# The convolution's input projection in three fp32r passes of high and low parts, in place of plain fp32

**Profiler page.** The page is one execution under the profiler, slowest core; times in us unless marked ns, Lnnn a source line. Parts: engine busy times, 40 slices in busy tenths (PEclk is TensorE's granted clock), DMA queues, the critical chain, the costliest instruction groups (busy, mean ns, idle before and its releaser), DMA issues.

```text
span 733.1 us, 11249 instructions; the slowest of 8 cores (730.6 to 733.1 us)
## 1 busy us (share of the span) xinstructions
PE 722.2 (99%) x4342; PEld 657.8 (90%) x4342; DVE 608.7 (83%) x846; ACT 411.4 (56%) x573; POOL 40.4 (6%) x53
## 2 busy tenths in 40 slices
PE   8999999999999999999999999999999999999996
PEld 6789999999999999999999998999887776778885
DVE  4977889788878887888788989799569879799996
ACT  3544645563356325642564444552367886788885
POOL 0011011001100110011000000000000000000000
PEclk9999999999999999999999999999999999999999
DMA  8775775676567656865694764893229999999992
GB/s 252 212 144 113 204 161 126 172 183 148 126 175 191 145 117 173 203 146 117 169 218 111 207 209 150 230 322 115 73 54 317 326 343 313 326 325 318 334 319 73
DMA packets 48317, 145.84 MB, mean 199 GB/s; under 512 B 4616, under 2 KB 4744, under 8 KB 48008
## 3 DMA queue, kind: packets, MB, share of 16 engines
q1 hardware_dynamic: 38448, 111.95, 48.6%
q0 software_dynamic: 6480, 23.60, 18.1%
q10 hardware_dynamic: 3336, 9.59, 4.4%
HBM read 144.59 MB, written 3.15 MB: 202 GB/s over the span
## 4 chain that ended last, share of the span: by engine, by line
PE 93%; DVE 3%; ACT 1%; DMA 1%; issue 1%; SPq 0%; DVEq 0%; ACTq 0%
PE ps L786 27%; PE ps L788 27%; PE ps L787 27%; PE ps L1015 2%; PE ps L842 2%; PE ps L854 2%; DMA w_raw<-weights 1%; PE ps L1271 1%; PE ps L1087 1%; DVE w_lo L609 1%; PE ps L1155 1%; PE ps L1180 1%; ACT w_hi L1344 1%; PE ps L1217 0%; DVE f_lo L1811 0%
## 5 line engine op out<-in xcount | busy, mean ns | idle before, releaser
L786 PE MATMUL ps<-s_hi,f_hi 128*128 128x320 f32 x560 | 173.9, 310 | 0.0
L788 PE MATMUL ps<-s_hi,f_lo 128*128 128x320 f32 x560 | 173.0, 309 | 0.0
L787 PE MATMUL ps<-s_lo,f_hi 128*128 128x320 f32 x560 | 173.0, 309 | 0.0
L1811 DVE TENSOR_TENSOR f_lo<-w_raw,f_hi 128x1024 fp32r<-128x1024 f32 x107 | 129.7, 1221 | 45.2 <-ACT f_hi L1353 45.1
L1353 ACT ACTIVATE f_hi<-w_raw 128x1024 fp32r<-128x1024 f32 x107 | 110.9, 1055 | 70.4 <-PE ps L788 40.3
L787 PEld LDWEIGHTS ps<-s_lo,f_hi 128*128 128x128 f32 x560 | 105.2, 188 | 0.1
L786 PEld LDWEIGHTS ps<-s_hi,f_hi 128*128 128x128 f32 x560 | 105.1, 188 | 0.1
L788 PEld LDWEIGHTS ps<-s_hi,f_lo 128*128 128x128 f32 x560 | 105.1, 188 | 0.0
L786 PE MATMUL ps<-d_hi,f_hi 128*128 128x320 f32 x312 | 96.5, 309 | 0.8 <-DVE x L1976 0.8
L609 DVE TENSOR_TENSOR w_lo<-w_raw,w_hi 128x1024 fp32r<-128x1024 f32 x75 | 90.5, 1221 | 7.4 <-ACT w_hi L1344 6.3
L788 PE MATMUL ps<-d_hi,f_lo 128*128 128x320 f32 x312 | 96.4, 309 | 0.0
(11 more groups left out here) (235 smaller groups left out, 1239.4 us busy)
## 6 DMA issues: line engine op xcount, KB each, us to landing
w_raw<-weights SPq DMA_DIRECT2D x152, 512.0 KB, 9.0
w_wide<-weights SPq DMA_DIRECT2D x54, 512.0 KB, 11.2
w_raw<-weights POOLq DMA_DIRECT2D x45, 512.0 KB, 8.8
x<-x_in SPq DMA_DIRECT2D x8, 320.0 KB, 8.5
bias_rows<-rel_ext ACTq DMA_DIRECT2D x4, 640.0 KB
bias<-bias_rows ACTq DMA_DIRECT2D x8, 320.0 KB, 7.7
gates<-b_gate ACTq DMA_DIRECT2D x1, 1536.0 KB, 10.4
w_raw<-weights SPq DMA_DIRECT2D x4, 256.0 KB, 8.7
```

What stands on the lines that cost most here:

```text
L786: nc.tensor.matmul(dst, sh, mh, start=start, stop=False, skip_group_check=chained)
L787: nc.tensor.matmul(dst, sh, ml, start=False, stop=False, skip_group_check=chained)
L788: return nc.tensor.matmul(dst, sl, mh, start=False, stop=stop, skip_group_check=chained)
L1811: nc.vector.tensor_tensor(f_lo[:, f_slot(p), :], whole_cut(p), f_hi[:, f_slot(p), :].bitcast(F32), ALU.subtract).then_inc(f_lo_done, 1)
```

**Starting point.**

| what | number |
| --- | --- |
| timed runs, median (lowest to highest) | 753.75 us (736.7 to 754.03) |
| profiled execution, its own time | 734.93 us |
| its span, slowest core | 733.1 us |
| TensorE (PE) busy | 722.2 us, 99% of the span |
| VectorE (DVE) busy | 608.7 us, 83% |
| ScalarE (ACT) busy | 411.4 us, 56% |
| chain that ended last | PE 93%, DVE 3%, ACT 1%, DMA 1% |
| L1015, the convolution's plain products, in the chain | 2% |
| granted TensorE clock, by core | 0.997 to 0.999 |

**Task.**

```python
h = rms_norm(x, mix_norm[l])
proj = h @ w_in[l]
u_conv, qkv, mq, g_logits = jnp.split(proj, [...], axis=-1)   # u_conv: 1024 columns
...
def conv_module(u, dw_w, dw_b, ln_g, ln_b, w_pw):
    a, g = jnp.split(u, 2, axis=-1)
    v = a * jax.nn.sigmoid(g)
    v = jnp.pad(v, ((0, 0), (CONV_KERNEL - 1, 0), (0, 0)))     # causal, 31 taps
    v = lax.conv_general_dilated(v, dw_w[:, None, :], ..., feature_group_count=CONV_WIDTH)
    v = v + dw_b
    v = jax.nn.silu(layer_norm(v, ln_g, ln_b))
    return v @ w_pw
```

**Modification.** The eight convolution units leave `PLAIN`, so that ScalarE makes their high parts and VectorE their low parts. The product is the three-pass `step` on `h_hi`, `h_lo` with `w_hi`, `w_lo`; it waits for `h_lo_done` instead of `scaled_done`, and for the unit's low part instead of its load. A raw slot of these units is now free when its low part is made, before it was free when TensorE had used it. `lo_on_vector` is true for all units, as it was already for all that are cut.

```diff
--- before.py
+++ after.py
@@ -293,7 +293,7 @@
 
 def lo_on_vector(u):
 
-    return u < U_CONV or u >= U_Q
+    return True
 
 
 def raw_slot(u):
@@ -315,7 +315,7 @@
 
 
 
-PLAIN = {*range(U_CONV, U_Q), U_OUT - 2, U_OUT - 1, U_OUT, U_OUT + 1, U_OUT + 2, U_OUT + 7}
+PLAIN = {U_OUT - 2, U_OUT - 1, U_OUT, U_OUT + 1, U_OUT + 2, U_OUT + 7}
 
 
 def is_cut(u):
@@ -1007,14 +1007,13 @@
                 for i in range(2):
                     u = U_CONV + 2 * t + i
 
-                    pe.wait_ge(w_loaded[raw_slot(u)[0]], 16 * raw_count(u))
+                    lo_wait(pe, u)
                     for k in range(KT):
                         if t == 0 and i == 0:
 
-                            pe.wait_ge(scaled_done, k + 1)
-                        mm = nc.tensor.matmul(bank(t)[:, i * GATE_AT:i * GATE_AT + CROWS],
-                                              w_raw[:, raw_slot(u)[0], k * P:(k + 1) * P], scaled[1][:, k, HN - CROWS:HN],
-                                              start=k == 0, stop=k == KT - 1)
+                            pe.wait_ge(h_lo_done, k + 1)
+                        mm = step(bank(t)[:, i * GATE_AT:i * GATE_AT + CROWS], weight(u, k * P, P),
+                                  both(h_hi, h_lo, ALL, k, slice(LOC - CROWS, LOC)), k == 0, k == KT - 1)
                     mm.then_inc(w_used, 1)
                 if t == 0:
 
@@ -1532,7 +1531,7 @@
             for i in range(2 * KT):
                 round_rows(i)
                 if i % 2 == 1:
-                    split_hi(U_MK + i // 2 + 2 + CUT)
+                    split_hi(min(U_MK + i // 2 + 2 + CUT, U_CONV + 2))
                     if 1 <= i // 2 <= MH:
                         keep_memory_keys(i // 2 - 1)
             after(U_MV + 3)
@@ -2068,6 +2067,7 @@
             normalise()
 
 
+            split_lo(U_CONV + CUT)
             for c in range(2):
                 dve.wait_ge(x_turned, c + 1)
                 nc.vector.tensor_copy(x_tok[:, c * BANK:(c + 1) * BANK], bank(4 + c)).then_inc(x_tok_done, 1)
@@ -2096,6 +2096,7 @@
                         count -= 1
 
             for t in range(CT):
+                split_lo(min(U_CONV + 2 * t + CUT, U_Q))
                 dve.wait_ge(glu_sig_done, t + 1)
                 nc.vector.tensor_tensor(conv_in[:, t, :], glu_sig[:, t % 2, :], bank(t)[:, 0:CROWS],
                                         ALU.mult).then_inc(conv_in_done, 1)
```

**Outcome.** Run time went up by 4.6%.

The changed kernel takes 772.11 us (median of 4 runs, 769.53 to 816.96), the kernel before beside it 745.23 us (736.07 to 754.03). Both medians hold runs in which the cores of a die were slowed; the undisturbed runs took 769.53 and 769.89 us against 736.07 and 736.7 us, and their ratio is 1.0458, 95% interval 1.0434 to 1.0481. The kernel is slower by 4.6%, 33.5 us between the fastest run of each.

A forecast was written before the change was run, and what follows sets the result against it. The prediction took TensorE to bound the kernel and added 9.1 us of wait, 4.4 us of extra products and 0.8 us for the seventh unit, 14.3 us on 735 to 737: about 751 us, range 743 to 771.

The forecast's parts named there:

- TensorE bounds the kernel at the change, and nothing later gives a delay back: Around the convolution: TensorE runs without a gap from 456.19 to 474.45 us, is 99% busy overall, so delays stay.
- The first product waits for a low part that VectorE makes only after both halves of the normalisation, until about 465.3 us: Convolution's first product: normalisation ends at 463.98 us, one low part takes 1.23 us, so TensorE idles 9.1 us.
- A pass of 160 columns costs what its weight load allows, 109 to 118 ns: Convolution's 192 products: 20.9 to 22.7 us in place of 17.4, so 3.5 to 5.3 us more.
- The low part of the seventh of the eight weight units costs 0.5 to 1 us more: Convolution weights: this low part waits for a sigmoid, itself behind a high part waiting for the fifth unit.
- Sum: 9.1 us of wait, 4.4 of passes, 0.8 of the seventh unit: Whole change: 14.3 us added to 735 to 737 us, about 751 us.
- The three terms: Convolution stage: idle wait 9.1 us, more products 4.4 us, the seventh unit's low part 0.8 us.
- The ways the time could come out otherwise: Convolution's narrow products: costing only their columns, about 739 us; or no quicker than plain ones, about 781 us.
- fall to 73 ns: Convolution's narrow products cost only their columns; stage shrinks to 14 us, kernel about 739 us; no separate chance given.
- as slow as a plain product of 272 ns: Convolution's narrow fp32r products run no quicker than plain ones; kernel about 781 us; no separate chance given.
- The predicted range: Whole kernel's time: 743 to 771 us around a forecast of 751 us.

**Why the prediction was wrong, and where it was right.**

**The main cause of the slowdown is TensorE's granted clock.** The change makes TensorE idle for 9.4 us ahead of the convolution's projection. In that time the granted clock falls from 1.0 to 0.50 (2.4 to 1.2 GHz), and the projection's 192 fp32r passes of 160 columns don't bring it back by themselves: on the slowest core it stays at 0.50 for the whole projection, 43 us, until the queries' 512-column products follow. With useless products run in the same wait, and all else of the change kept, the clock stayed at 1.0 and the kernel took 749.25 us in place of some 769.7, about 20 us less. The loss up to the queries' first product, 34.2 us on the slowest core, divides into

| part | us | shown by |
| --- | --- | --- |
| idle wait for the first low part | 9.6 | first product at 465.6 us with the wait filled, 465.7 in the change, instead of 456.0 us |
| three narrow passes in place of one plain product, at full clock | 4.7 | the projection with the wait filled, 456.0 to 474.18 us before and 465.6 to 488.47 us now |
| half clock | 19.9 | queries' start at 508.39 against 488.47 us with the wait filled |

Point by point:

- *TensorE bounds the kernel at the change, and nothing later gives a delay back.* Right to within a microsecond. Each kernel's time follows the start of the queries, the stage behind the projection. With the low parts made before the wait they started 5.3 us later and the kernel took 4.6 us more; with the old plain products behind the wait it was 11.2 and some 11 us, with the wait filled 14.3 and 14.0, with passes of 256 columns 17.7 and 16.9, with filler behind the wait 25.9 and 25.3, and in the change itself 34.2 and 33.5 us.
- *The first product waits for a low part that VectorE makes only after both halves of the normalisation, until about 465.3 us.* Right, 465.7 us.
- *A pass of 160 columns costs what its weight load allows, 109 to 118 ns.* Right at the full clock: 0.111 us with the wait filled, while 256 columns started every 0.118 us. The Trainium skill, "TensorE: Matmul & The Clock Gate", section "LDWEIGHTS (loading the stationary operand)", gives a load of 128 columns as 128/1.2, 107 ns. The trace agrees at the full clock, with 0.111 us from pass to pass; at half clock the passes came every 0.213 us, and there the measurement decides. Three passes, 0.33 us, thus replace one plain product of 0.272 us.
- *The low part of the seventh of the eight weight units costs 0.5 to 1 us more.* A wait of this kind is there when the first wait is filled, but 0.3 us long; in the change itself the slowest core has none, as its passes run at half speed.
- *Sum: 9.1 us of wait, 4.4 of passes, 0.8 of the seventh unit.* This is the step that failed. The sum has no term for the clock: the prediction priced the idle time at its own length, and put what it does to the speed of the products behind it at nothing, without a reason. The missing term measured 19.9 us. The same wait put in front of the old plain products cost 11.2 us and not 8, since up to 6 us of what followed ran at half clock; in front of the narrow passes it cost its length and 20 us more. The three terms themselves nearly hold: with the clock kept up, their sum of 14.3 us met 14.0 us measured (749.25 against 735.26 us), the wait being 0.5 us longer and the rest 0.5 us shorter than predicted.
- *The ways the time could come out otherwise.* Neither was the one that came. The passes did not fall to 73 ns, and a narrow fp32r pass is not as slow as a plain product of 272 ns; that it went every 0.213 us was the clock. The predicted range went up to 771 us, and that 769.7 us lies inside it is luck, since nothing in the working led there.

The Trainium skill, "TensorE: Matmul & The Clock Gate", section "HAM oscillation — how this bites in real kernels", describes just this, a wait that throttles TensorE so that the next stretch of products starts at half rate. The trace agrees, with 0.50 behind the 9.4 us wait. The section "What's actually happening" of the same page of the Trainium skill ties the return of the clock to how busy the engine has lately been; here the engine was recorded busy without a gap, 49 records in the 10 us from 490 us on, and on the slowest core the clock did not return for 43 us, so a busy TensorE in the trace is no sign that it will. The measurement decides.

The rival explanation, that the three narrow passes take the clock down by themselves, fell twice: with the low parts made before the wait could arise, the same 192 passes ran at 1.0 and the kernel took 740.42 us; and behind 84 records of plain filler, which had brought the clock back in 4.4 us, they ran at 1.0 too. They don't lower it, they only fail to raise it. It takes both fp32r and the small width for that: with 256 columns in place of 160, at the same 0.213 us per pass, the clock was back in at most 5.7 us and the kernel took 752.16 us, and with plain products of 160 columns it was back in at most 5.9 us.

Two things stay open. Why narrow fp32r passes don't bring the clock back is not shown. Nor is why some cores regain it about the end of the eight transposes in the middle of the projection, at 476 to 479 us, and others not. It makes their spans 751 to 754 us against 767 to 768 us, and the slowest core sets the time. It isn't tied to a core: in the profiled run cores 1, 2 and 5 were the long ones, in another core 7 alone, at 767.7 us.

**What to carry to other kernels.**

An idle time of TensorE has two prices, its length and what the products behind it cost at half clock; ask of every new wait on the critical engine what runs right after it, since narrow fp32r passes may leave the clock down until wide or plain products come. When an operand needs preparing by another engine, place the preparation by when TensorE wants it, ahead of long unrelated work of that engine; doing so took this change from 4.6% slower to 0.65% slower. And an fp32r pass of 160 columns, one per 0.111 us, is hardly quicker than one of 256 columns, 0.118 us, so three of them, 0.33 us, bring nothing over one plain product of 0.272 us: what is left with everything else put right is still a loss.

**What the runs showed of the hardware that was not expected.**

- After 9.4 us without work the granted clock was at 0.50, and 192 passes of 160 columns at one per 0.213 us left it there for up to 43 us; plain products (128 or 160 columns, two records each) had it back in 3.0 to 5.9 us, fp32r passes of 256 columns in 3.7 to 5.7 us, and on the slowest core 512-column ones in 2.6 us (508.4 to 511.0 us).
- At half clock an fp32r pass of 256 columns started every 0.213 us, just as one of 160 columns did; behind the wide ones the clock was back in at most 5.7 us, behind the narrow ones on no core before 11 us.
- At the full clock the same narrow passes kept it: 1.00 throughout, in three kernels.
- Cores that run the same program regained the clock at two different moments, some 33 us apart, and this split their spans into two groups some 15 us apart.
- Filling a wait with products whose result is thrown away made the kernel 20 us faster.
